# Twenty gathered dot products moved from the up projection to the down projection of a PEER layer, with another PSUM bank for a key tile and a wait of GpSimd in the merge

**Trace summary.** One profiled execution on the slowest core, in us unless ns is written; L12 is line 12 of the kernel. 1 busy time (PEld: TensorE's weight loads), 2 busy tenths in 40 slices (PEclk: granted clock), 3 DMA queues, 4 the chain that ended last, 5 costly groups with the idle time before them and its releaser, 6 DMA issues.

```text
span 4430.1 us, 56001 instructions
## 1 busy us (share of the span) xinstructions
PE 4164.2 (94%) x20963; PEld 3602.2 (81%) x20963; DVE 2911.5 (66%) x3253; ACT 1385.8 (31%) x1596; POOL 1295.4 (29%) x667
## 2 busy tenths in 40 slices
PE   7899999999999999898988998799999999999997
PEld 2588888888877778688988998799998788888886
DVE  0423777566656655756899875576667777777777
ACT  0322333344431121322332775222222222222221
POOL 0001333111102200223555444577772121211110
PEclk9799999999999999898999999899999999999998
DMA  8324777100125552674655578999998988888884
GB/s 295 110 67 133 213 212 214 36 33 33 45 63 180 170 199 86 162 168 107 171 167 166 150 198 222 310 351 336 341 346 309 327 315 333 326 315 311 311 320 152
DMA packets 669706, 919.70 MB, mean 208 GB/s; under 512 B 131275, under 2 KB 496899, under 8 KB 633219
## 3 DMA queue, kind: packets, MB, share of 16 engines
q1 hardware_dynamic: 591635, 565.03, 41.0%
q0 software_dynamic: 40928, 285.23, 17.7%
q10 hardware_dynamic: 37008, 67.65, 5.3%
HBM read 848.59 MB, written 69.22 MB: 207 GB/s over the span
## 4 chain that ended last, share of the span: by engine, by line
PE 60%; issue 15%; DMA 10%; DVE 10%; ACT 2%; POOL 2%; SPq 1%; ACTq 0%; POOLq 0%; DVEq 0%
PE ps L122 19%; PE ps L123 18%; PE ps L124 18%; DMA pu<-in_peer_u_dram 7%; DVE ring L1936 2%; PE ps L2545 2%; DMA wm<-in_w_mod_dram 2%; DVE pT L1808 2%; PE ps L2098 2%; DVE wl L1353 2%; DMA gel<-gelu_scratch 1%; ACT wh L895 1%; POOL pql L774 1%; DVE ring_e L1820 1%; SPq L616 0%
## 5 line engine op out<-in xcount | busy, mean ns | idle before, releaser
L122 PE MATMUL ps<-h2h,pTuh 128*128 128x384 f32 x2048 | 710.7, 347 | 91.3 <-POOL pTul L799 90.5
L799 POOL TENSOR_TENSOR pTul<-pT,pTuh 128x1024 fp32r<-128x1024 f32 x256 | 646.5, 2526 | 409.2 <-ACT pTuh L1189 407.4
L123 PE MATMUL ps<-h2l,pTuh 128*128 128x384 f32 x2048 | 698.4, 341 | 0.0
L124 PE MATMUL ps<-h2h,pTul 128*128 128x384 f32 x2048 | 698.0, 341 | 0.0
L122 PE MATMUL ps<-vDh,coh 128*128 128x512 f32 x1536 | 598.5, 390 | 4.0 <-DVE vDl L1461 3.8
L123 PE MATMUL ps<-vDl,coh 128*128 128x512 f32 x1536 | 598.3, 390 | 0.0
L124 PE MATMUL ps<-vDh,col 128*128 128x512 f32 x1536 | 598.1, 389 | 0.0
L1189 ACT ACTIVATE pTuh<-pT 128x1024 fp32r<-128x1024 f32 x256 | 271.2, 1059 | 779.6 <-DVE pT L1808 775.6
L1808 DVE STREAM_TRANSPOSE pT<-pu 128x1024 f32<-128x1024 f32 x256 | 316.3, 1239 | 267.5 <-DMA pu<-in_peer_u_dram 210.1
L122 PEld LDWEIGHTS ps<-h2h,pTuh 128*128 128x128 f32 x2048 | 395.7, 193 | 101.5 <-POOL pTul L799 80.4
L1274 ACT ACTIVATE vDh<-vraw 128x2048 fp32r<-128x2048 f32 x128 | 245.4, 1917 | 731.1 <-PE ps L124 615.4
(11 more groups left out here) (343 smaller groups left out, 7842.8 us busy)
## 6 DMA issues: line engine op xcount, KB each, us to landing
vraw<-in_peer_v_dram SPq DMA_DIRECT2D x128, 1024.0 KB, 6.6
mbuf<-in_w_mod_dram SPq DMA_DIRECT2D x64, 1024.0 KB, 5.9
pu<-in_peer_u_dram ACTq DMA_DIRECT2D x256, 256.0 KB, 6.5
pu<-in_peer_u_dram SPq DMA_DIRECT2D x256, 256.0 KB, 5.9
wraw<-in_w_in_dram SPq DMA_DIRECT2D x48, 1024.0 KB, 8.3
wm<-in_w_mod_dram SPq DMA_DIRECT2D x16, 2048.0 KB, 8.4
gelu_scratch<-act_g SPq DMA_DIRECT2D x128, 192.0 KB, 3.6
route_scratch<-route SPq DMA_DIRECT2D x24, 1024.0 KB, 6.1
```

The costliest lines, as they stand in the source:

```text
L122: pe.matmul(out, lh, rh, start=first, stop=False)
L123: pe.matmul(out, lh, rl, start=False, stop=False)
L124: return pe.matmul(out, ll, rh, start=False, stop=last)
L799: pool.tensor_tensor(pTul[s][:, c, :], pT[s][:, c, :], pTuh[s][:, c, :].bitcast(fp32), ALU.subtract).then_inc(u_lo, 1)
```

**Old kernel.**

| | us |
|---|---|
| time before, median of 3 runs (4404.82 to 4427.74) | 4417.96 |
| the profiled execution, its own time | 4431.73 |
| its span in the profile | 4430.1 |
| PE busy | 4164.2 (94%) |
| PE's weight loads busy | 3602.2 (81%) |
| DVE busy | 2911.5 (66%) |
| ACT busy | 1385.8 (31%) |
| POOL busy | 1295.4 (29%) |

**Computes.**

```python
def _mixer_out(q, k, v, f, ga, gb, w_o_mla, w_fourier, w_out):
    y_a = _attend_blocks(q, k, v).reshape(B, S, N_HEADS * V_DIM) @ w_o_mla
    y_b = _fourier_mix(f) @ w_fourier
    merged = jax.nn.sigmoid(ga) * y_a + jax.nn.sigmoid(gb) * y_b
    return merged @ w_out

def _peer(h, wq, keys, u, v):
    ...
    idx = jnp.take_along_axis(cand_i, pos, axis=-1)
    w = jax.nn.softmax(top_s, axis=-1)
    def one(args):
        hb, ib, wb = args
        a = jnp.einsum('td,thkd->thk', hb, u[ib], preferred_element_type=jnp.float32)
        coef = (wb * jax.nn.gelu(a, approximate=False)).astype(v.dtype)
        return jnp.einsum('thk,thkd->td', coef, v[ib])
```

**Patch.**

`DOTS_UP` = 108 of the 128 dots stay ahead of the down products. The last 20 (`BEHIND`) are taken in the down stage, against a copy of the tokens in SBUF (`h2keep`) that ScalarE makes once the 108 are done. `rows_added` spreads 20 + 128 steps of VectorE over the same down units as the 128 before, and the GELU of the dots and its product with the weights come after the 20th. The fifth down tile waits for the copy. The load of `g2row`, which lies at the same place as `h2keep`, moves to a later unit. In the attention the second key tile goes to bank 2 instead of bank 5, so TensorE waits for the earlier pair's output (`o_set`) only before the values. In the merge GpSimd's product for step m, from the second step on, waits until VectorE has split the weights of that step.

```diff
+BEHIND = 20
+DOTS_UP = SLOTS - BEHIND
...
+        h2keep = sb("h2keep", 96, [P, D])
...
         def rows_before(i):
             n = max(0, i - LATE - 2)
-            return EARLY + min(3 * n, (LEFT - 3) * n // (NK - LATE - 2) + 3)
+            return EARLY + min(3 * n, (DOTS_UP - EARLY - 3) * n // (NK - LATE - 2) + 3)
...
         def rows_added(n):
-            return int(SLOTS * sum(spare[2:max(2, n)]) / sum(spare[2:NK - 8])) if n < NK - 8 else SLOTS
+            rows = BEHIND + SLOTS
+            return int(rows * sum(spare[2:max(2, n)]) / sum(spare[2:NK - 8])) if n < NK - 8 else rows
+
+        GELU_AT = 1 + min(n for n in range(2, NK) if rows_added(n + 1) >= BEHIND)
...
-                if n == 12:
+                if n == GELU_AT + 4:
...
-                if n == 14:
+                if n == GELU_AT + 6:
                     sp.wait_ge(mod_kept, 32)
+                    sp.wait_ge(ring_used, SLOTS)
                     sp.dma_start(g2row[:, :], mod_d[1:2, :].to_broadcast([P, D])).then_inc(g2_in, 16)
...
-            with pool.Fori(0, DC) as m:
+            unit(2, 16)
+            with pool.Fori(1, DC) as m:
+                pool.wait_ge(w_lo, 2 * m + NPX + 1)
                 unit(2, 16 * m + 16)
...
+            for k in range(DOTS_UP, SLOTS):
+                gather_u(k)
             for k in range(SLOTS):
                 gather_v(k)
...
             def attention_pair(p, last=False):
                 B = (pb[4], pb[5])
                 for h in range(2):
-                    tile_hi(p, 4 + h, kTh[:, h, 0:T], B[h][:, :])
+                    tile_hi(p, 4 + h, kTh[:, h, 0:T], (pb[4], pb[2])[h][:, :])
...
-            act.wait_ge(ring_used, SLOTS)
-            act.activation(scoef[:, :], dots[:, :], ACT.Gelu).then_inc(gelu_set, 1)
+            act.wait_ge(ring_used, DOTS_UP)
+            act.activation(h2keep[:, :], h2tok, ACT.Copy).then_inc(gelu_set, 1)
             act.wait_ge(u_lo, 2 * NK)
             for n in range(2, NK):
                 down_unit(n)
+                if n == GELU_AT:
+                    act.wait_ge(ring_used, SLOTS)
+                    act.activation(scoef[:, :], dots[:, :], ACT.Gelu).then_inc(gelu_set, 1)
...
-            def dot(k):
+            def dot(k, rows=h2tok):
...
+            dve.wait_ge(a_done, NK)
             dve.wait_ge(gelu_set, NK + 1)
-            ch.link(dve.tensor_tensor(scoef[:, :], scoef[:, :], sw[:, :], ALU.mult))
-            dve.wait_ge(a_done, NK)
...
                 for k in range(rows_added(n), rows_added(n + 1)):
-                    axpy(k)
+                    if k < BEHIND:
+                        dot(DOTS_UP + k, h2keep[:, :])
+                    else:
+                        if k == BEHIND:
+                            dve.wait_ge(gelu_set, NK + 2)
+                            ch.link(dve.tensor_tensor(scoef[:, :], scoef[:, :], sw[:, :], ALU.mult))
+                        axpy(k - BEHIND)
...
             def attention_pair(p, last=False):
                 B = (pb[4], pb[5])
-                if not isinstance(p, int) or p > 0:
-                    pe.wait_ge(o_set, 2 * p)
                 key_part(p, 1)
...
+                if not isinstance(p, int) or p > 0:
+                    pe.wait_ge(o_set, 2 * p)
                 value_rows(0)
...
                     if p == 0 and run == 0 and j == 4:
-                        pe.wait_ge(ring_used, SLOTS)
+                        pe.wait_ge(ring_used, DOTS_UP)
+                        pe.wait_ge(gelu_set, NK + 1)
```

More of the change, by code:

```diff
@@ L1523, in attention_pair @@
                 for h in range(2):
-                    tile_lo(p, 4 + h, kTl[:, h, 0:T], B[h][:, :], kTh[:, h, 0:T])
+                    tile_lo(p, 4 + h, kTl[:, h, 0:T], (pb[4], pb[2])[h][:, :], kTh[:, h, 0:T])
                 tile_lo(p, 6, kTl[:, :, T:NKEY], B[0][:, :].rearrange("p (h t) -> p h t", h=2), kTh[:, :, T:NKEY])
@@ L1931, in ring_count @@
                 return 16 * (n // 4) + 16 + (8 * EARLY if n % 4 < 2 else 0)
-            def dot(k):
+            def dot(k, rows=h2tok):
                 n = k - EARLY
                 dve.wait_ge(ring_in[n % 4], ring_count(n))
-                dve.scalar_tensor_tensor(out=ring[n % 4][:, :], in0=ring[n % 4][:, :], scalar=1.0, in1=h2tok, op0=ALU.mult,
+                dve.scalar_tensor_tensor(out=ring[n % 4][:, :], in0=ring[n % 4][:, :], scalar=1.0, in1=rows, op0=ALU.mult,
                                          op1=ALU.mult, accum_out=dots[:, k:k + 1]).then_inc(ring_used, 1)
@@ L2253, in key_part @@
                 tile(p, 4 + h, T, lambda c: (pkh[:, c, cols], pkl[:, c, cols], ckvh[:, c, 0:T], ckvl[:, c, 0:T]),
-                     pb[4 + h][:, :]).then_inc(pj_done, 1)
+                     (pb[4], pb[2])[h][:, :]).then_inc(pj_done, 1)
             def attention_pair(p, last=False):
                 B = (pb[4], pb[5])
-                if not isinstance(p, int) or p > 0:
-                    pe.wait_ge(o_set, 2 * p)
                 key_part(p, 1)
```

**Effect.** Faster: a run takes 1.3% less time than it did.

| | us |
|---|---|
| the kernel before, median of 4 runs (4404.65 to 4427.74) | 4411.39 |
| the changed kernel, median of 4 runs (4353.29 to 4364.69) | 4358.67 |
| ratio, 95% interval | 0.9872 [0.9847, 0.9897] |
| the profiled execution of the changed kernel, its own time | 4353.29 |
| its span in the profile | 4351.6 |

The change made the kernel faster by 1.3%, about 56 us by the ratio (interval 45 to 67 us); the two medians alone lie 52.7 us apart. The two profiled executions lie further apart, 78.5 us of span, because the profiled one of before was slower than the four timed beside it (4431.73 us). The times give the size of the gain, the traces its place.

The account below looks back on a forecast made before the run. The prediction took the DMA engines as the limit of the up stage's gather part. Its terms, -45 - 6 - 3 + 8 = -46 us, gave 4372 us, between 4335 and 4412 us, with 0.77 for faster by over 0.5%.

Parts of the forecast that it names:

- 37 us for the moved dots, net: Up and down stages together: 45 us off the gather part, less 8 us added in the down stage.
- The gather part is bound by transfers, -45 us: Up stage's gather part: full DMA engines hold blocks at 10.1 us; 21 MB fewer lets them reach TensorE's floor, 45 us saved.
- What would stay: Gather part's first blocks, with most of the idle time, keep nearly the same gathers; so 45 us counted, not 61.
- The down stage hides the moved work for 8 us: Down stage: moved bytes and 20 dots mostly hide; 8 us added for late VectorE units and the token rows' copy.
- The other bank of the key tile, -6 us: Attention stage: the other bank frees TensorE from 6.3 us of waits for output copies, 6 us saved.
- GpSimd's wait in the merge, -3 us: Merge: GpSimd's wait may take 3 of the 13 us that TensorE waits for split weights.

**Why the prediction was right, with one term badly sized.**

**The outcome.** I forecast 4372 us (46 us faster); the kernel took 4358.67 us against 4411.39, a ratio of 0.9872 [0.9847, 0.9897], 56 us faster by it. Two causes carry it. Moving 20 of 116 gathers and their dots out of a stage in which the DMA engines were full (share 0.99) is worth about 29 us: with that alone the ratio was 0.9934 [0.9909, 0.9958]. GpSimd's wait in the merge is worth about 22 us: alone it gave 0.9949 [0.9922, 0.9976]. The other bank of the key tile gives the attention stage 9.6 us; it was not run alone, but the attention took 493.3 us with it and 502.9 to 503.1 us in all six kernels without it, one of them with the new wait of GpSimd and one with the moved dots. The three add up to about 60 us, which the interval of the whole, 45 to 67 us, holds.

That the forecast came within 10 us is in part luck: I had 37 us for the moved dots, net, where about 29 were timed (18 to 40), and 3 us for GpSimd's wait where the stage gave 19 to 20, so the two misses pull against each other.

**The gather part is bound by transfers, -45 us: right.** I reasoned that the part ran 10.1 us a block over a TensorE floor of 8.5 us because the DMA engines were full, and that the bytes of 20 gathers would bring it to the floor. Where 20 gathers fetched an eighth of their rows and VectorE did all 116 dots, the part took 580.5 us, the same as with the dots moved alone; where the same 20 dots were cut short and all bytes moved, it took 621.2 us and the kernel's ratio was 1.0004 [0.9978, 1.0030]. In all it took 617.4 to 625.8 us in four kernels with all bytes and 569.2 to 580.5 us in three with fewer, so the saving is 37 to 57 us, with my 45 inside. Behind the early stall of the changed kernel a block took 8.3 us (579 matmuls in 100 us), the floor. The blocks' own loads on ScalarE's queue landed 9.6 us after their issue before (median), 8.3 us with the bytes of 20 gathers gone and 9.9 us with the 20 dots cut short: they are what the gathers delay. The trace of before had hinted at it: VectorE's transposes waited for the block's own load, and not the other way round. Waits from 2726 to 3400 us before (us in total, times, longest):

```profile
ACT pTuh L1189 <- DVE pT L1808: 449.4, 118, 22.6
DVE pT L1808 <- DMA pu<-in_peer_u_dram: 202.4, 48, 22.4
...
PE ps L122 <- POOL pTul L799: 72.7, 23, 17.5
```

This is the chain from a late load to TensorE, which names GpSimd although the load is what was late. In the changed kernel TensorE's part of it is 35.6 us in 6 waits, from 2690 to 3380 us.

Two of my readings on the way were wrong. I said that TensorE idles, at a granted clock of 0.80, where the DMA share saturates. The stretch that I read this from, 2800 to 2850 us with TensorE busy 30.75 of 50 us, had a share of 0.87 (the 50 us ahead of it 1.04, at a clock of 0.81), and at 1.02, from 2900 to 3000 us, TensorE was busy 98.43 of 100 us. That same stretch was also no case of bandwidth left over, as I called it. After the change TensorE was busy 100 of 100 us at a share of 1.03: a full share does not by itself mean an idle TensorE; what tells is a wait that ends at a load.

**What would stay: right.** I left the stall of the first blocks out of the gain, since they keep nearly the same gathers. It stayed: in the first 100 us after the first gather TensorE was busy 65 us before and 65 us after the change. At its worst it was busy 31 of 50 us at 0.80 of the clock in both. What the stall itself comes from was not tried. Of its two levels, 1.2 and 2.4 GHz, the clock thus spent part of that window at the lower one, once TensorE had paused for up to 16 us at a time; behind the stall it was at the full one.

**The down stage hides the moved work for 8 us: right in size, its reason only in part.** I had put the 8 us down to units where VectorE comes late and to the copy of the token rows to SBUF. The down products took 7.4 us longer, with the moved dots alone 7.8 us. Over their first 1000 us VectorE's busy share went from 0.74 to 0.78 and the DMA share from 0.86 to 0.90, where I had 0.79 and 0.94. TensorE waited 4.4 us more there, and its granted clock was 0.95 between 3400 and 3500 us, behind and among these waits, where the lowest 100 us before had 0.98; together it did 4353 matmuls in the 1000 us and not 4386. No wait for the copy shows. The loss lies in the first units, where TensorE waited 5.3 us in one piece for VectorE's split of a `peer_v` tile; in the same window ScalarE, ahead of that split, had waited for the tile's load. That the load is the cause there is read from the trace and was not tried.

**The other bank of the key tile, -6 us: somewhat small.** TensorE's waits for the copies of the earlier pair's output fell from 7.1 to 0.7 us (the 6.3 us that I counted left out the first of them), and the stage shrank by 9.6 us. The stage thus shrank by more than the waits that its rows show; this rest was not taken apart.

**GpSimd's wait in the merge, -3 us: the step that failed.** It gave 19 to 20 us of the stage in the traces, and about 22 us (11 to 34) of the time when it was the only change. I took the 13 us that TensorE waited for split weights as VectorE's ordinary lateness, and did not ask why VectorE was late. I also read them in a window that ended inside the merge; over the whole of it they are 16.9 us in 14 waits, and all of them went. The timeline of one step before (start us, duration us) shows the reason:

```profile
1473.54 3.63 POOL L760 TENSOR_TENSOR mbuf<-mbuf,silu 128x2048 f32<-128x2048 f32 x1 [14.43 <-DMA mbuf<-in_w_mod_dram]
1474.55 4.77 DVE L1353 TENSOR_TENSOR wl<-wraw,wh 128x2048 fp32r<-128x2048 f32 x1 [1.26 <-ACT wh L895]
```

GpSimd ends at 1477.17 us and VectorE 2.15 us later, at 1479.32; alone that split takes 2.29 us. So it had hardly moved while GpSimd ran. After the change the multiply begins when the split is done, and now it is another operation that stands behind it:

```profile
1457.94 2.29 DVE L1367 TENSOR_TENSOR wl<-wraw,wh 128x2048 fp32r<-128x2048 f32 x1 [1.26 <-ACT wh L906]
1460.40 3.63 POOL L767 TENSOR_TENSOR mbuf<-mbuf,silu 128x2048 f32<-128x2048 f32 x1 [12.94 <-DVE wl L1367]
...
1461.68 0.69 DVE L1649 TENSOR_TENSOR mt<-ps,gate 128x512 f32<-128x512 f32 x1 [1.44 <-PE ps L126]
1462.52 2.06 DVE L1651 TENSOR_TENSOR merged<-mt,mt 128x512 f32 x1
```

`merged` reads two SBUF tiles and grew from 0.69 to 2.06 us, ending 0.55 us after GpSimd; `mt`, with one operand in PSUM, keeps its 0.69 us beside GpSimd. TensorE needs the split at once and `merged` only at the end of the stage, so the delay became free here. That the overlap itself was the cost is shown by a kernel whose multiply was cut to a sixteenth, started by the same load as before and without any new wait: split 2.31 us (4.68 before), merge 273.8 us (295.7 before), ratio 0.9963 [0.9941, 0.9986]. The Trainium skill states this in "SBUF — State Buffer", section "SBUF: two separate sides": VectorE and GpSimd share a pair of ports as an exclusive lock, taken for a whole instruction by a GpSimd operation or, against a GpSimd operation that reads SBUF, by a VectorE operation with two SBUF inputs, and the later one blocks. The trace agrees, with 2.15 us of VectorE left after GpSimd's end.

A hint stood in the page of before: the split `wl` had a mean of 3225 ns over 81 instructions of two sizes, the same kind of split of `vDl`, all of the larger size, 2301 ns. But the hint alone does not price the loss: most of those splits lie ahead of the attention, where from 290 to 780 us 43 of them took 3642 ns on the mean and TensorE waited for none. With the merge term at the 16.9 us that TensorE waited for splits there, the sum is 60 us in place of 46, which the timed 45 to 67 us hold.

**What to carry to other kernels.**

In a stage where the DMA share is 1.0 and the chain behind TensorE's waits ends at a load, moving bytes to a stage with share left shortens it. Their time at the measured rate (here 61 us for 21 MB at 345 GB/s) is the most that this gives: the stage gave 37 to 57 us, since its early stall stays and TensorE's floor ends the gain, and the other stage took 7 to 8 back. Cutting the arithmetic there was worth nothing that could be measured. Where the same operation at the same size has two different means in a profile, look for what runs beside it: if it is GpSimd against a VectorE operation with both inputs in SBUF, one semaphore wait can let the urgent one go first. Here it removed all of the waits; the delay moved to `merged` (0.69 to 2.06 us), which had the time. Look for that first where TensorE waits a little in every step; where it does not wait, as in the stage ahead of the attention, the slow splits cost nothing.

**What the hardware showed beside that.**

Waits that the profile shows as 16.9 us in the merge cost 19 to 20 us of stage, and 6.4 us of them in the attention 9.6 us, so short waits of TensorE cost a little more here than their rows say. The DMA engines moved 320 to 333 GB/s over the whole gather part at a share of 0.98 to 1.00, whether its bytes were cut or not, and 345 GB/s at a share of 0.92 in a window of the down stage, so the rate alone does not tell how full the engines are.
